# Rotary rotations of the mixer stage: rows exchanged by transfers inside SBUF, in place of a product with a constant matrix

**Profiler page.** How to read it: one execution, slowest core, us unless ns; L and a number is a source line. 1 busy time by engine, 2 the same in 40 slices (tenths; PEclk the granted TensorE clock), 3 DMA queues, 4 the chain that set the end, 5 groups by cost and what they waited for, 6 DMA issues and landing times.

```text
span 3303.0 us, 41174 instructions
## 1 busy us (share of the span) xinstructions
PE 3207.2 (97%) x15279; PEld 2625.2 (79%) x15279; DVE 1788.8 (54%) x2676; ACT 1298.1 (39%) x1849; POOL 205.3 (6%) x230
## 2 busy tenths in 40 slices
PE   8979999999999999999999999999999999999998
PEld 6759877888888888876788888888888678888887
DVE  7368695445543555336765555345553576655532
ACT  4237664233332333223365333333322325633322
POOL 1001100010000000010200000110000021010000
PEclk9969999999999999999999999999999999999999
DMA  5320023323333333333312333333333322233332
GB/s 133 93 64 2 20 77 90 96 83 102 102 90 96 94 102 88 99 112 77 73 37 72 91 102 92 94 94 98 93 94 97 95 59 56 69 90 102 94 93 61
DMA packets 518873, 278.59 MB, mean 84 GB/s; under 512 B 39499, under 2 KB 510384, under 8 KB 518611
## 3 DMA queue, kind: packets, MB, share of 16 engines
q1 hardware_dynamic: 513154, 262.77, 28.7%
q0 software_dynamic: 4224, 13.34, 1.5%
q10 hardware_dynamic: 1360, 0.66, 0.1%
HBM read 266.19 MB, written 2.14 MB: 81 GB/s over the span
## 4 chain that ended last, share of the span: by engine, by line
PE 90%; DVE 6%; ACT 2%; issue 1%; DVEq 0%; DMA 0%; POOL 0%; ACTq 0%; POOLq 0%
PE bank L381 25%; PE bank L382 25%; PE bank L383 25%; PE bank L974 5%; PE bank L955 4%; PE bank L963 3%; PE bank L2411 1%; DVE wlo L357 1%; PE bank L2383 1%; DVE xc L1915 0%; PE bank L1728 0%; PE bank L2396 0%; PE bank L693 0%; ACT prob L1004 0%; PE bank L1709 0%
## 5 line engine op out<-in xcount | busy, mean ns | idle before, releaser
L381 PE MATMUL bank<-hhi,whi 128*128 128x512 f32 (+1 forms) x2504 | 1000.6, 400 | 8.9 <-DVE wlo L357 5.7
L383 PE MATMUL bank<-hlo,whi 128*128 128x512 f32 (+1 forms) x2504 | 977.0, 390 | 0.0
L382 PE MATMUL bank<-hhi,wlo 128*128 128x512 f32 (+1 forms) x2504 | 976.7, 390 | 0.0
L357 DVE TENSOR_TENSOR wlo<-raw,whi 128x1024 fp32r<-128x1024 f32 x485 | 609.2, 1258 | 580.5 <-ACT whi L350 571.9
L350 ACT CAST whi<-raw 128x1024 fp32r<-128x1024 f32 x485 | 506.0, 1048 | 408.4 <-PE bank L383 394.6
L381 PEld LDWEIGHTS bank<-hhi,whi 128*128 128x128 f32 (+1 forms) x2504 | 470.6, 188 | 126.4 <-issue 21.4
L382 PEld LDWEIGHTS bank<-hhi,wlo 128*128 128x128 f32 (+1 forms) x2504 | 470.3, 188 | 108.7 <-issue 12.3
L383 PEld LDWEIGHTS bank<-hlo,whi 128*128 128x128 f32 (+1 forms) x2504 | 470.0, 188 | 99.8
L381 PE MATMUL bank<-uhi,whi 128*128 128x512 f32 x880 | 348.5, 396 | 0.0
L382 PE MATMUL bank<-uhi,wlo 128*128 128x512 f32 x880 | 348.0, 395 | 0.0
L383 PE MATMUL bank<-ulo,whi 128*128 128x512 f32 x880 | 348.0, 395 | 0.0
(11 more groups left out here) (446 smaller groups left out, 3616.9 us busy)
## 6 DMA issues: line engine op xcount, KB each, us to landing
raw<-in_ffn_w_gate SPq DMA_DIRECT2D x88, 512.0 KB, 4.0
raw<-in_ffn_w_up SPq DMA_DIRECT2D x88, 512.0 KB, 3.8
raw<-in_w_in SPq DMA_DIRECT2D x78, 512.0 KB, 3.8
raw<-in_ffn_w_down SPq DMA_DIRECT2D x64, 512.0 KB, 3.9
raw<-in_w_out SPq DMA_DIRECT2D x24, 512.0 KB, 4.0
raw<-in_ffn_w_down SPq DMA_DIRECT2D x32, 384.0 KB, 3.4
raw<-in_w_gate SPq DMA_DIRECT2D x22, 512.0 KB, 4.0
raw<-in_w_up SPq DMA_DIRECT2D x22, 512.0 KB, 3.8
```

What stands on the lines that cost most here:

```text
L357: k.nc.vector.tensor_tensor(k.wlo[:, slot, :], k.raw[:, slot, :], k.whi[:, slot, :].bitcast(F32), ALU.subtract)\
L381: mm(out, whi, hi(kc), start=start and i == 0, stop=False)
L382: mm(out, wlo, hi(kc), start=False, stop=False)
L383: last = mm(out, whi, lo(kc), start=False, stop=stop and i == kcs - 1)
```

**Old kernel.**

| | us |
|---|---|
| median of three executions | 3303.85 |
| lowest, highest | 3302.48, 3305.55 |
| the profiled execution, its own time | 3304.79 |
| its span | 3303.0 |
| PE busy | 3207.2 |
| DVE busy | 1788.8 |
| ACT busy | 1298.1 |
| POOL busy | 205.3 |

**Reference program.**

```python
def apply_rope(x, ang):
    half = x.shape[-1] // 2
    xf = x.astype(jnp.float32)
    x1, x2 = xf[..., :half], xf[..., half:]
    cos, sin = jnp.cos(ang), jnp.sin(ang)
    return jnp.concatenate([x1 * cos - x2 * sin, x1 * sin + x2 * cos], axis=-1).astype(x.dtype)
def axial_rope(x, ang_row, ang_col):
    half = x.shape[-1] // 2
    return jnp.concatenate([apply_rope(x[..., :half], ang_row), apply_rope(x[..., half:], ang_col)], axis=-1)
# MLA:  q = rms_norm(q, q_norm);  q = concat([q[..., :64], apply_rope(q[..., 64:], ang)])   (keys alike)
# GQA:  q = axial_rope(rms_norm(q, q_norm), ang_row, ang_col)                               (keys alike)
```

**Patch.** The constant matrix, its product on PE, its PSUM bank and its two loads per layer go. A new SBUF tile `swapped` (two buffers) takes their place. In slot s, as soon as the STT is done, ACT issues transfers from `ntmp` to `swapped`, each of 16 rows of 512 floats (32 KB): two for a latent rotation (rows 64 to 95), eight for a grouped one (all 128 rows). In slot s + 1 DVE waits for them to land, multiplies `swapped` by the sine table in place, and adds it to the head. The signs are multiplied into the sine table on the host. The loads of the grouped tables become two. Unused branches of `normalize`, which the first network calls without rotations, are dropped; its instructions stay.

```diff
+    sign = np.tile(np.repeat(np.array([-1.0, 1.0], f), 16), 4)[:, None]
+    c["mlasin"], c["gqasin"] = c["mlasin"] * sign, c["gqasin"] * sign
...
+    turned_rows = lambda r: slice(64, MD) if r < 8 else slice(0, P)
+    halves = lambda r: [(at, at + 16 - 32 * h) for at, h in
+                        ((at, at // 16 % 2) for at in range(turned_rows(r).start, turned_rows(r).stop, 16))]
...
     @k.block.tensor
         def slot(s):
-            if s in rotations:
-                r = rotations[s]
-                rows = rope(r)["rows"]
-                pe.wait_ge(*k.xn_done.at(7 + r + 1))
-                if r >= 1:
-                    pe.wait_ge(*k.rope_sin.at(r))
-                if r == 8:
-                    pe.wait_ge(*gqa_ready)
-                nc.tensor.matmul(rotated[0:rows, :], rot[0:rows, 0:rows], tmp[0:rows, r % 2, :], start=True, stop=True)\
-                    .then_inc(*k.rot_done.up())
...
     @k.block.scalar
+            if s in spreads and items[spreads[s]]["rope"]:
+                r = spreads[s] - 7
+                act.wait_ge(*k.xn_done.at(7 + r + 1))
+                if r >= 2:
+                    act.wait_ge(*k.rope_out.at(r - 1))
+                for to, at in halves(r):
+                    act.dma_start(swapped[to:to + 16, r % 2, :], tmp[at:at + 16, r % 2, :])\
+                       .then_inc(k.swap_landed[r % 2], 16)
             if s in turns:
...
     @k.block.vector
-                dve.wait_ge(*k.rot_done.at(r + 1))
-                nc.vector.tensor_tensor(tmp[0:rows, 2, :], rotated[0:rows, :], sin[0:rows, :], ALU.mult)\
+                dve.wait_ge(k.swap_landed[r % 2], swaps[r])
+                nc.vector.tensor_tensor(swapped[rows, r % 2, :], swapped[rows, r % 2, :], sin[rows, :], ALU.mult)\
                     .then_inc(*k.rope_sin.up())
                 dve.wait_ge(*k.rope_sin.at(r + 1))
                 dve.wait_ge(*k.rope_cos.at(r + 1))
-                nc.vector.tensor_tensor(out, out, tmp[0:rows, 2, :], ALU.add).then_inc(*k.rope_out.up())
+                nc.vector.tensor_tensor(out[rows], out[rows], swapped[rows, r % 2, :], ALU.add)\
+                    .then_inc(*k.rope_out.up())
```

More of the change, by code:

```diff
@@ L839, in _, with normalize @@
                                 ALU.subtract).then_inc(*k.rn_ready.up())
-def normalize(k, items, back, parts, heads, tmp=None):
+def normalize(k, items, back, parts):
     nc = k.nc
@@ L847, in normalize @@
     n = len(items)
-    ropes = [i for i in range(n) if "rope" in items[i]]
-    splits = [i for i in range(n) if "split" in items[i]]
     @k.block.tensor
@@ L862, in _ @@
                 spread(i + 1)
-            if i in ropes:
-                r, it = ropes.index(i), items[i]
-                pe.wait_ge(*k.xn_done.at(i + 1))
-                if r >= 1:
-                    pe.wait_ge(*k.rope_sin.at(r))
[L868 to L877, removed]
@@ L893, in _ @@
-        for i in range(n):
-            it = items[i]
-            rows = it["rows"]
-            dve.wait_ge(*k.spread_done.at(i + 1))
[L897 to L923, removed]
+        for i, it in enumerate(items):
+            dve.wait_ge(*k.spread_done.at(i + 1))
+            nc.vector.scalar_tensor_tensor(out=it["out"], in0=it["src"], scalar=it["gain"],
+                                           in1=k.bank[5 - i % 2][0:it["rows"], :], op0=ALU.mult, op1=ALU.mult)\
+                .then_inc(*k.xn_done.up())
@@ L1434, in first_norms @@
                    gain=vector(k, "k_norm_g", 1 + c // 2)[:, 0:1]) for c in range(4)]
-    normalize(k, items, back, scales[1], NORM1_HEADS)
+    normalize(k, items, back, scales[1])
 def head_parts(k, dve, q, stacked, h):
@@ L2290, in mixer_inputs @@
     scales = [sb("rparts", [P, T], F32R) for _ in range(2)]
-    cos, sin, rot = sb("cos", [P, T]), sb("sin", [P, T]), sb("rot", [P, P])
+    cos, sin, swapped = sb("cos", [P, T]), sb("sin", [P, T]), sb("swapped", [P, 2, T])
     qraw, vtmp, tmp = sb("qraw", [P, 2, T]), sb("vtmp", [P, 2, T]), sb("ntmp", [P, 3, T])
@@ L2306, in _ @@
         pool.dma_start(backm[:, :, :], k.consts["backm"].bitcast(F32R)).then_inc(*k.stage_landed.up(by=16))
-        for tile, name in ((cos, "mlacos"), (sin, "mlasin"), (rot, "mlarot")):
+        for tile, name in ((cos, "mlacos"), (sin, "mlasin")):
             pool.dma_start(tile[:, :], k.consts[name]).then_inc(*k.stage_landed.up(by=16))
@@ L2313, in mixer_inputs @@
     into_ready, tables_ready = k.into_landed.all(), k.stage_landed.all()
-    gqa_ready = (k.stage_landed.sem, k.stage_landed.total + 48)
+    gqa_ready = (k.stage_landed.sem, k.stage_landed.total + 32)
     ones_done = (k.q_zero.sem, k.q_zero.total + 2)
@@ L2351, in mixer_inputs @@
     rope = lambda r: items[7 + r]
+    turned_rows = lambda r: slice(64, MD) if r < 8 else slice(0, P)
+    halves = lambda r: [(at, at + 16 - 32 * h) for at, h in
+                        ((at, at // 16 % 2) for at in range(turned_rows(r).start, turned_rows(r).stop, 16))]
+    swaps = [k.swap_loads[r % 2] + sum(16 * len(halves(i)) for i in range(r % 2, r + 1, 2)) for r in range(11)]
+    k.swap_loads = [swaps[10], swaps[9]]
     by_row = lambda ap, j: ap.rearrange("p (r j) -> p r j", j=j)
@@ L2369, in mixer_inputs @@
     s_lam = lambda i, n=1: lam[:, P + i:P + i + n]
-    rotated, spread_bank, sums_bank, turn_bank = k.bank[6], k.bank[5], k.bank[4], k.bank[7]
+    spread_bank, sums_bank, turn_bank = k.bank[5], k.bank[4], k.bank[7]
     @k.block.tensor
@@ L2583, in _ @@
                 r = rotations[s]
-                rows, out = rope(r)["rows"], rope(r)["tile"]
-                if r >= 1:
-                    dve.wait_ge(*k.rope_out.at(r))
+                rows, out = turned_rows(r), rope(r)["tile"]
+                if r == 0:
+                    dve.wait_ge(*tables_ready)
                 if r == 8:
                     dve.wait_ge(*gqa_ready)
-                dve.wait_ge(*k.rot_done.at(r + 1))
-                nc.vector.tensor_tensor(tmp[0:rows, 2, :], rotated[0:rows, :], sin[0:rows, :], ALU.mult)\
+                dve.wait_ge(k.swap_landed[r % 2], swaps[r])
+                nc.vector.tensor_tensor(swapped[rows, r % 2, :], swapped[rows, r % 2, :], sin[rows, :], ALU.mult)\
                     .then_inc(*k.rope_sin.up())
@@ L2637, in _ @@
         pool.wait_ge(*k.rope_cos.at(8))
-        for tile, name in ((cos, "gqacos"), (sin, "gqasin"), (rot, "gqarot")):
+        for tile, name in ((cos, "gqacos"), (sin, "gqasin")):
             pool.dma_start(tile[:, :], k.consts[name]).then_inc(*k.stage_landed.up(by=16))
@@ L2810 @@
 t5_done t5_ready stage_landed both_ready dup_hi dup_lo gathered tiles_turned tiles_copied rn_ready rn_split xn_done spread_done rope_cos
-rot_done rope_sin rope_out reordered lat_hi lat_lo lat_done small_ready q_zero na_ready qk_done exp_done p_turned pt_copied
+rope_sin rope_out reordered lat_hi lat_lo lat_done small_ready q_zero na_ready qk_done exp_done p_turned pt_copied
 pv_done o_read o_added factor_used low_done scale_ready bias_ready hid_done hid_turned hidT_ready rep_zero rep_ready cmp_zero gate_tanh z_ready
@@ L2830, in build @@
          k.t5_done, k.t5_ready, k.stage_landed, k.both_ready, k.dup_hi, k.dup_lo, k.gathered, k.tiles_turned, k.tiles_copied,
-         k.rn_ready, k.rn_split, k.xn_done, k.spread_done, k.rope_cos, k.rot_done, k.rope_sin, k.rope_out, k.reordered, k.lat_hi,
+         k.rn_ready, k.rn_split, k.xn_done, k.spread_done, k.rope_cos, k.rope_sin, k.rope_out, k.reordered, k.lat_hi,
          k.lat_lo, k.lat_done, k.small_ready, k.q_zero, k.na_ready, k.qk_done, k.exp_done, k.p_turned, k.pt_copied, k.pv_done,
@@ L2860, in build @@
         k.stacked, k.slot_loads = [sem(f"stacked{i}") for i in range(2)], [0, 0]
+        k.swap_landed, k.swap_loads = [sem(f"swap_landed{i}") for i in range(2)], [0, 0]
         k.x_landed = [sem(f"x_landed{i}") for i in range(TB)]
```

2 lines of the change are left out of this document (removed).

**Effect.** Run time stayed within half a per cent, up by 0.41%.

The changed kernel takes **3317.22 us** (median of 6 runs, 3314.73 to 3324.0) against 3305.07 of the kernel before (6 runs): 1.0041 times as long, 95% interval 1.0031 to 1.0052, so 12 us slower. The prediction was 3318.7. The profiled execution of the changed kernel took 3316.79 us (span 3315.0), that of before 3304.79 (span 3303.0).

What follows compares the result with a forecast made beforehand. PE, busy 97% of the span, was taken as the bound. Per layer 8.9 us lost on grouped heads less 1.5 won on latent ones, times 2 layers, is 14.8 us more: 3318.7 us against the median of 3303.85, range 3303 to 3332.

Steps and rivals of the forecast that it cites:

- What goes: On PE, 22 rotations at 0.88 us each go, 19.4 us of PE time; the matrix loads count 0.
- What DVE pays: Behind each STT, sine product, POOL's product and add come one after another, 2.7 us for 2.0: 0.7 more per rotation.
- The latent heads: Per layer, DVE's pace holds PE and DVE is late for the chain of scales: 1.5 us won of 7.0.
- The issues: On ACT, a latent rotation's transfers cost 1.1 us, a grouped one's eight 0.51 + 7 x 0.634 = 4.95.
- the rival of short issues: A 16-row issue costs ACT 0.41 us (3308 in all) or 0.26 (3303); chance 0.20.
- The grouped heads: Per layer, ACT's issues delay its copies; PE stands 4.4, 5.1 and 2.0 us, less three rotations: 8.9 us lost.
- the clock: PE's stalls in the grouped heads may halve its clock, 3 us per layer; taken as 0, +6 kept for the range.
- The sum: (8.9 - 1.5) x 2 layers = 14.8 us more for the whole kernel.

Runs made afterwards that it cites:

- pool_latent: Against sp_pool: the two transfers of a latent head are issued from POOL too, so ACT issues none; 3287.35 us, ratio 0.9948 to the kernel before.
- cos_dve: Against the changed kernel: DVE takes the cosine product too and POOL does none; 3311.9 us, ratio 1.0023 to the kernel before.
- sp_pool: Against the changed kernel: cosine product on DVE, each grouped head's eight transfers issued four from SP and four from POOL; 3291.02 us, ratio 0.9965 to the kernel before.
- swap32: Against the changed kernel: a grouped head has four transfers of 32 rows in place of eight of 16; 3303.74 us against 3304.72 of the kernel before.
- latent_swap: Against the changed kernel: only latent heads by transfers, grouped ones by the product as before; 3297.54 us, ratio 0.9979 to the kernel before.
- grouped_swap: Against the changed kernel: only grouped heads by transfers, latent ones by the product as before; 3326.33 us, ratio 1.0074 to the kernel before.
- copy_first: Against the changed kernel: in each slot ACT copies the turn's bank before it issues the transfers; 3318.97 us, ratio 1.0051 to the kernel before.

**Why the prediction was right, and where it was not.**

- **What goes** (19.4): right. pool_latent gets 18.4 of it in the four stretches, 16.3 by the medians.
- **What DVE pays** (0.7 more per rotation): the mechanism was right, the size was not. The step added three whole durations, 0.7 + 1.29 + 0.69 = 2.7. Measured are 2.4: the three overlap in part, since POOL is done 1.17 behind the sine product's end and the addition ends 0.54 after that. The growth is 0.4, and another 0.1 passes between the STT's start and the sine product's (0.78 in place of 0.66). The Trainium skill, page "SBUF — State Buffer", section "SBUF: two separate sides", says that the port shared by DVE and POOL is held whole by one of them. The trace agrees, in POOL's 1.29 that became 1.8 behind the sine product, and in the sine product's 1.78 where POOL came first.
- **The latent heads** (1.5 won per layer): sign right, 4.1 and 3.8 measured. From the STT of r = 0 to that of r = 7 1.2 are won, where the working had 0.9 lost. Two slots last 8.11, where 8.5 were expected, as before; and the 0.9 for the late first `wlo` doesn't show, as the STT of r = 1 comes 4.33 behind that of r = 0, in place of 4.40 (DVE had waited 1.14 for PE there). From r = 7 to the second mark 3.0 are won, where 2.4 was worked out. The first grouped spread comes as late against PE as the prediction said (1.36, and 1.2 to 1.4 in the working). But 0.41 of that was waited before too, so 0.95 had to be taken off, and not 1.5.
- **The issues** (0.51, then 0.634; 4.95 for eight): right, 5.00. Taking the one row with both ends in SBUF, and not a cheaper row of another kind, was the choice that decided: the rival of short issues (0.26 to 0.41) would have given 3303 to 3308. The Trainium skill, page "DMA: Bandwidth & Descriptors", section "Issuing engines are not separate DMA queues", has the sequencer's time usually small relative to the transfer. Here it is not: one issue holds ACT 0.61 us and eight hold it 5.00, while one transfer lands in 2.0.
- **The grouped heads** (stalls 4.4, 5.1, 2.0, in sum 11.5; 8.9 lost): 3.99, 3.44 and none, 7.4 in sum, and 9.2 lost. What is missing in the stalls is in the clock (4.2), which the prediction put at 0 with the reason that slow work would fall into time that PE would stand anyway. Behind the first stall that holds: the copy of 1613.97 sets the next turn, however late PE comes. Behind the second it holds in part. At full clock PE would have been ready at 1618.05 (an estimate, 1614.61 + 3.44) and would have stood until the copy of 1619.10 was done, at 1619.69; it came at 1620.62. So the slow work took the place of the third stall, and some 0.9 more was lost to the clock. That 9.2 is still so near to 8.9 has some luck in it: ACT's list was 0.5 shorter than worked out, as its third copy ends 19.3 us behind the STT of r = 8 (1600.38 to 1619.69) and not 19.85.
- **The sum** (+14.8): 10.5 in the stretches, since the latent heads won 5.0 more in both layers than worked out and the grouped ones lost 0.7 more. That the median fell within 1.5 us of the forecast is in part luck: in the profiled execution the shift of 2.75 us ahead of the rotations, which the prediction didn't have, makes up for some of the difference.

**What to carry to other kernels.**

Count a transfer by the time that its issue holds the engine that issues it, times the number of transfers, and read that price from a row with the same kind of ends; then look what is queued behind it on that engine. Pick the issuer among the engines with nothing due: with the cosine product on DVE in both, the same 80 transfers cost 7 us when issued from ACT (cos_dve) and gave 16 when issued from SP and POOL (pool_latent). An operation given to POOL was no help here, where DVE waits for its result and both read and write SBUF.

**What was not expected of the hardware.**

- The issue price was the same for 16 and for 32 rows (0.61 us on ACT), and POOL's is lower than ACT's and SP's: 0.48 against 0.61 and 0.59. POOL's transfers land in 1.9 us (median, pool_latent), no later than ACT's 2.0 in the changed kernel. The Trainium skill, page "DMA: Bandwidth & Descriptors", section "Issuing engine by pattern", calls the path of SP and ACT generally faster; for these small transfers the runs show the reverse for the issue.
- The first network, whose instructions are the same in all kernels here, is not equally long in all profiled executions: at the first mark the kernels stand between 1.0 us early (sp_pool) and 2.8 us late (the changed kernel, swap32) against before. The granted clock differs there; from 200 to 230 us, before and after:

```profile
200.00:230.00 30.00, 22.84 (x95) 19.29 (x94) 19.72 (x37) 7.37 (x12) 0.00 (x0) 0.61 0.00 0
```

```profile
200.00:230.00 30.00, 25.74 (x92) 21.45 (x92) 18.47 (x33) 5.32 (x8) 0.00 (x0) 0.50 0.00 0
```

Of the eleven profiled executions five are 2.7 to 2.8 us late and have 0.50 there (the changed kernel, latent_swap, grouped_swap, swap32, copy_first). Five have 0.61 and are not late, and pool_latent lies between, with 0.51 and 1.35 us. Which kernel gets which is not settled, and no run here was made to tell chance from cause. It is the size of what the sums above leave open.
